# A position transform over half the columns, mirrored by VectorE, with the first gate weights prepared in the same stage

## The diff under test

The latent position transform is computed by its cosine sums for positions 0 to 256 (257 columns) and its sine sums for positions 1 to 255 (255 columns), both in one PSUM bank. VectorE then writes all 512 positions: it copies the cosine sums, subtracts the mirrored sine sums from the mirrored cosine sums into positions 257 to 511, and adds the sine sums at positions 1 to 255. The constant matrix shrinks from 2 MB to 1 MB. The second channel block uses banks b0 and b1 instead of b2 and b3. The rounding of the first gate chunk by ScalarE and its remainder by VectorE are placed between the two blocks of the Fourier stage, two pieces after each. ScalarE keeps the copies of the context part.

```diff
@@ -39,6 +39,7 @@
 EPS = 1e-5
 NEG = -1.0e30
 BW = 512
+NCOS = T_LAT // 2 + 1
 ROWS = 36
 GM = 100
 SUB = 32
@@ -91,7 +92,7 @@
         at += a.shape[1]
     consts = np.concatenate([a for _, a in parts], 1).astype(np.float32)
     c512, s512 = positions(T_LAT)
-    dft = np.stack([c512.reshape(4, P, T_LAT), s512.reshape(4, P, T_LAT)]).astype(np.float32)
+    dft = np.concatenate([c512[:, 0:NCOS], s512[:, 1:NCOS - 1]], 1).reshape(4, P, T_LAT).astype(np.float32)
     inv = np.zeros((P, 2, T))
     for g, w in enumerate(WINDOWS):
         for t0, n, _ in SEG:
@@ -143,12 +144,10 @@
         fill(("v", j), f"b{j % 2}")
     for j in range(NT):
         fill(("ab", j), f"b{j % 2}")
-    for c in range(2):
-        fill(("four", c, 1), "b2")
-        fill(("four", c, 0), "b3")
-    for c in range(2):
-        fill(("pool", c, 1), "b0")
-        fill(("pool", c, 0), "b1")
+    for part in ("four", "pool"):
+        for c in range(2):
+            fill((part, c, 1), "b0" if c else "b2")
+            fill((part, c, 0), "b1" if c else "b3")
     for u in range(2 * NT):
         fill(("S", u), "b3")
         if u >= 2:
@@ -221,7 +220,7 @@
     chunks = []
     mixer = [("fp", ktiles(w_in0, COL_FP, 512), ("fp", 3, 0)), ("k", ktiles(w_in0, COL_K, 512), ("k", 3, 0)),
              ("q", ktiles(w_in0, COL_Q, 512), ("q", 3, 0)), ("v", ktiles(w_in0, COL_V, 512), ("v", NT - 1)),
-             ("dft", dft_d.rearrange("s k p n -> p (s k) n"), ("four", 1, 0)),
+             ("dft", dft_d.rearrange("k p n -> p k n"), ("four", 1, 0)),
              (("gate", 1, 0), gate(1, 0), ("G", 4)), (("gate", 1, 1), gate(1, 1), ("G", 9)),
              (("gate", 2, 0), gate(2, 0), ("G", 14)), (("gate", 2, 1), gate(2, 1), ("G", 19)),
              ("o", ktiles(w_in0, COL_O, 512), ("o", NT - 1)),
@@ -512,6 +511,8 @@
             a = loads[name][0]
             return ring[:, a * SLOT:(a + 1) * SLOT].rearrange("p (k n) -> p k n", k=k)
 
+        dft_cols = ring[:, loads["dft"][0] * SLOT:loads["dft"][0] * SLOT + 4 * T_LAT].rearrange("p (k n) -> p k n", k=4)
+
         def loaded(eng, name):
 
             slot, n = loads[name]
@@ -604,7 +605,7 @@
                 name, src, slot, former = chunks[n]
                 if former is not None:
                     take(sp, former)
-                sp.dma_start(weights(name), src).then_inc(slot_loaded[slot], 16)
+                sp.dma_start(dft_cols if name == "dft" else weights(name), src).then_inc(slot_loaded[slot], 16)
             for k in range(KD):
                 sp.dma_start(mod_ring[:, k], mod_src(0, k)).then_inc(mod_loaded[k], 16)
                 if k == 0:
@@ -961,19 +962,19 @@
             for j in range(NT):
                 take(act, ("ab", j))
                 release(nc.scalar.copy(ab[:, j].rearrange("p c n -> p (c n)"), bank(j % 2)), ("ab", j))
+            loaded(act, ("gate", 1, 0))
             for cc_ in range(2):
-                for s in (1, 0):
-                    name = ("four", cc_, s)
-                    take(act, name)
-                    release(nc.scalar.copy(fourT[:, cc_, seg(s)], bank(gbank(name))[:, 0:SEG[s][1]]), name)
+                name = ("four", cc_, 0)
+                take(act, name)
+                release(nc.scalar.copy(fourT[:, cc_, 0:T_CTX], bank(gbank(name))[:, 0:T_CTX]), name)
+                for q in range(2 * cc_, 2 * cc_ + 2):
+                    round_piece(("gate", 1, 0), q)
             for cc_ in range(2):
                 for s in (1, 0):
                     name = ("pool", cc_, s)
                     take(act, name)
                     release(nc.scalar.activation(poolT[:, cc_, seg(s)], bank(gbank(name))[:, 0:SEG[s][1]], ACT.Copy,
                                                  scale=vecT[:, 20 + cc_:21 + cc_]), name)
-
-            round_chunk(("gate", 1, 0))
 
             def merge_gate(s):
 
@@ -1298,7 +1299,20 @@
             split_chunk("v")
             mod(2)
             ch(nc.vector.memset(ones_cols, 1.0), wait=False)
-            split_chunk(("gate", 1, 0))
+            def four_both_halves(c_):
+
+                name = ("four", c_, 1)
+                take(dve, name)
+                both = bank(gbank(name))
+                cos, sin = both[:, 0:NCOS], both[:, NCOS:T_LAT]
+                lat = fourT[:, c_, T_CTX:T]
+                ch(nc.vector.tensor_copy(lat[:, 0:NCOS], cos))
+                ch(tt(lat[:, NCOS:], lat[:, NCOS - 2:0:-1], sin[:, ::-1], ALU.subtract))
+                release(tt(lat[:, 1:NCOS - 1], lat[:, 1:NCOS - 1], sin, ALU.add), name)
+            for c_ in range(2):
+                four_both_halves(c_)
+                for q in range(2 * c_, 2 * c_ + 2):
+                    split_piece(("gate", 1, 0), q)
 
             def merge_step(s):
 
@@ -1798,20 +1812,20 @@
                     i = mm(bank(j % 2)[:, c_ * 256:(c_ + 1) * 256], zfT[:, c_, tok(j)], chan, start=True, stop=True)
                 filled(i, name)
             loaded(pe, "dft")
-            dft = weights("dft")
             for nm in (("ab", 3), ("ab", 4)):
                 was_read(pe, nm)
             for c_ in range(2):
                 name = ("four", c_, 1)
                 begin(pe, name)
-                for k in range(8):
-                    j, part = 1 + k % 4, k // 4
-                    i = mm(bank(2), ab[:, j, c_, part * P:(part + 1) * P], dft[:, 4 * part + j - 1], start=(k == 0), stop=(k == 7))
+                for part, at in enumerate((slice(0, NCOS), slice(NCOS, T_LAT))):
+                    for j in range(1, NT):
+                        i = mm(bank(gbank(name))[:, at], ab[:, j, c_, part * P:(part + 1) * P], dft_cols[:, j - 1, at],
+                               start=(j == 1), stop=(j == NT - 1))
                 filled(i, name)
                 name = ("four", c_, 0)
                 begin(pe, name)
                 for part, m in ((0, "c128"), (1, "s128")):
-                    i = mm(bank(3)[:, 0:P], ab[:, 0, c_, part * P:(part + 1) * P], const(m), start=(part == 0), stop=(part == 1))
+                    i = mm(bank(gbank(name))[:, 0:P], ab[:, 0, c_, part * P:(part + 1) * P], const(m), start=(part == 0), stop=(part == 1))
                 filled(i, name)
 
             pe.wait_ge(S["pooled_ready"], 1)
```

## The computation

```
zf4 = zf.reshape(Bn, T, B_GROUPS, B_GW)            # 4 groups of 64 channels
y_f = fftn(zf4, axes=(1, 3), norm="ortho").real.reshape(Bn, T, B_W) @ w_pb
ga, gb, gc = split(sigmoid(zg), 3)                 # zg: part of u @ w_in
out = (ga * y_a + gb * y_f + gc * y_p) @ w_out
```

## Where the time went without the edit

| | us |
|---|---|
| median of 3 runs | 960.49 (958.89 to 961.69) |
| the profiled execution | 960.32, span 958.4 |
| PE busy in the span | 862.0 (90%) |
| DVE busy | 462.7 (48%) |
| ACT busy | 294.4 (31%) |
| chain of waits: PE / DMA / DVE | 65% / 18% / 8% |
| window 208 to 224 us: PE, DVE, ACT busy | 15.16, 0.00, 1.55 |
| window 224 to 230 us: PE, DVE, ACT busy | 3.29, 1.32, 4.49 |

### Profiler output for the unedited kernel

The page is one execution under the profiler, slowest core; times in us unless marked ns, Lnnn a source line. Parts: engine busy times, 40 slices in busy tenths (PEclk is TensorE's granted clock), DMA queues, the critical chain, the costliest instruction groups (busy, mean ns, idle before and its releaser), DMA issues.

```text
span 958.4 us, 19832 instructions
## 1 busy us (share of the span) xinstructions
PE 862.0 (90%) x7522; PEld 619.6 (65%) x7522; DVE 462.7 (48%) x955; ACT 294.4 (31%) x508; POOL 248.2 (26%) x381
## 2 busy tenths in 40 slices
PE   1799989998999999998999999949999979999952
PEld 0388868865777777776666688736777635555521
DVE  3644762002273537463132589675456543465428
ACT  1442312113132313233021411262345522355314
POOL 2268810000020000000000030014556544555440
PEclk9999998899999999999999997959999989999976
DMA  9977675532060302142020431899989999999662
GB/s 308 405 259 267 244 286 188 187 131 99 12 122 23 143 12 99 44 176 88 1 88 1 183 147 44 279 369 386 409 328 407 407 408 407 407 400 407 272 225 109
DMA packets 65240, 210.30 MB, mean 219 GB/s; under 512 B 8166, under 2 KB 8556, under 8 KB 62124
## 3 DMA queue, kind: packets, MB, share of 16 engines
q1 hardware_dynamic: 51536, 175.55, 48.2%
q0 software_dynamic: 9888, 29.16, 9.2%
q10 hardware_dynamic: 3772, 5.00, 1.6%
HBM read 189.71 MB, written 19.98 MB: 219 GB/s over the span
## 4 chain that ended last, share of the span: by engine, by line
PE 65%; DMA 18%; DVE 8%; POOL 3%; ACT 2%; SPq 2%; issue 1%; ACTq 0%; DVEq 0%; POOLq 0%
PE ps L1755 26%; PE ps L2020 10%; DMA staged<-in_w_up 8%; PE ps L1668 7%; PE ps L2004 5%; PE ps L1741 5%; DMA ring<-in_w_in 2%; PE ps L1866 2%; DMA staged<-in_w_down 2%; DMA ring<-in_w_mod 2%; PE ps L1809 1%; POOL R_x L734 1%; PE ps L2047 1%; POOL R_x L733 1%; SPq L659 1%
## 5 line engine op out<-in xcount | busy, mean ns | idle before, releaser
L2020 PE MATMUL ps<-expert_w,R_p 128*32 128x256 f32 x3072 | 180.5, 387 | 14.7 <-DVE R_p L1562 13.7
L2020 PEld LDWEIGHTS ps<-expert_w,R_p 128*32 128x32 f32 x3072 | 106.8, 112 | 79.9 <-DVE R_p L1562 15.3
L1755 PE MATMUL ps<-w_hi,uT_hi 128*128 128x512 f32 x320 | 133.9, 418 | 3.3 <-DVE w_lo L1220 2.2
L1220 DVE TENSOR_TENSOR w_lo<-ring,w_hi 128x1024 fp32r<-128x1024 f32 x52 | 67.9, 1338 | 126.3 <-ACT w_hi L888 125.7
L1755 PE MATMUL ps<-w_lo,uT_hi 128*128 128x512 f32 x320 | 127.3, 398 | 0.0
L2004 PE MATMUL ps<-expert_w,R_p 128*32 128x256 f32 x1536 | 92.1, 379 | 0.7 <-ACT R_p L1084 0.7
L1051 ACT COPY expert_w<-staged 128x1024 f32 (+1 forms) x87 | 86.0, 1045 | 19.1 <-PE ps L2020 7.2
L1582 DVE COPY expert_w<-staged 128x1024 f32 x105 | 69.5, 696 | 43.5 <-PE ps L2020 19.4
L1755 PEld LDWEIGHTS ps<-w_hi,uT_hi 128*128 128x128 f32 x320 | 60.9, 190 | 20.2 <-issue 5.2
L2004 PEld LDWEIGHTS ps<-expert_w,R_p 128*32 128x32 f32 x1536 | 53.0, 110 | 30.7 <-DVE small L1616 1.1
L1755 PEld LDWEIGHTS ps<-w_lo,uT_hi 128*128 128x128 f32 x320 | 60.8, 190 | 14.3
(11 more groups left out here) (347 smaller groups left out, 1385.5 us busy)
## 6 DMA issues: line engine op xcount, KB each, us to landing
staged<-in_w_up SPq DMA_DIRECT2D x128, 512.0 KB
staged<-in_w_down SPq DMA_DIRECT2D x64, 512.0 KB
ring<-in_w_in SPq DMA_DIRECT2D x11, 2048.0 KB, 8.6
R_d<-in_w_mod SPq DMA_DIRECT2D x13, 1024.0 KB, 6.1
ring<-in_w_mod SPq DMA_DIRECT2D x8, 1024.0 KB, 20.5
y_slots<-R_s ACTq DMA_DIRECT2D x1, 4608.0 KB, 18.8
ring<-in_w_out SPq DMA_DIRECT2D x2, 2048.0 KB, 7.7
R_p<-in_w_mod SPq DMA_DIRECT2D x3, 1024.0 KB, 6.5
```

The lines of the kernel that those rows point to most:

```text
L1220: tt(lo[:, at], weights(name)[:, at], hi[:, at].bitcast(F32), ALU.subtract).then_inc(S["w_split"], 1)
L1755: i = mm(out, parts(k)[a][:, tok(j)], w[b][:, k], start=(k == 0 and a + b == 0), stop=(k == KD - 1 and b == 1))
L2020: m = mm(ps[SUB * g:SUB * (g + 1), i, 0:256], xT[i][:, SUB * k:SUB * (k + 1)], expert_w[:, k, 256 * g:256 * (g + 1)], start=(k == 0), stop ...
```

## Forecast, written ahead of the run

TensorE was taken to bound the Fourier stage: transforms end at about 216.6 instead of about 224 us, and the first gate starts at about 220.6 us, 9.5 us earlier. Predicted 951.3 us, range 947.5 to 955.0.

## On the chip

Run time went down by 0.84%.

The kernel takes 951.54 us (950.65 to 953.78, 5 runs) against 960.49 us (958.89 to 961.69, 5 runs): ratio 0.9916, 95% interval 0.9899 to 0.9933. That is a gain of 0.84%, clear of the noise. The profiled execution took 950.65 us with a span of 948.8 us, 9.6 us shorter than before. TensorE is busy for 850.3 us, 11.7 us less.

The account below looks back on a forecast made before the run.

Parts of the forecast that it names:

- Transforms: Fourier stage, 16 transform matmuls: half the columns, about 7.3 us less TensorE work; at worst a few tenths back per half.
- The second transform's wait for the copy of the first bank: Between the two transforms: the wait for the first bank's copy, 0.6 us (215.73 to 216.39), disappears.
- VectorE's mirror: Fourier stage: three VectorE operations of about 256 columns per half, some 1.3 us each half, overlapped with TensorE in the first.
- The second mirror: Behind the transforms' end at about 216.6 us: listed among the work standing before the first gate's start.
- First gate at about 220.6 us: After mirroring, last pooling matmul and ScalarE's rounding and copies: the first gate starts then, 9.5 us earlier.
- ScalarE's order behind the transforms: Between transforms and first gate: ScalarE's two rounding pieces and pool copies, in order, let the gate start about 220.6 us.
- No gain counted in the first gate: First gate, 7.35 us against 5.58 us for the second: no gain counted, up to 1.7 us possible.
- the shorter gap ahead: Ahead of the first gate: a shorter gap could give up to 1.7 us back in that gate.
- The saving travels to the end: After the mixer: the load at 547.96 us is chained behind matmuls, so the saving reaches the end, less expert-stage scatter.
- The forecast's way to a slower kernel: ScalarE waits for a gate chunk landing only by 227.7 us: first gate near 234 us, end about 964.5; slower 0.03.

Follow-up runs that it names:

- the three other variants: Changed kernel with late gate-weight preparation, 952.07 us; kernel before with only early preparation, 958.44 us; kernel before with only halving and mirror, 954.49 us.
- all seven kernels: Kernel before, changed kernel, and five variants: preparation undone (0.9918), preparation alone (0.9983), banks undone (953.09 us), halving undone (0.9975), halving alone (0.9933).
- two others: Kernel before with only the early preparation of gate weights, 958.44 us; changed kernel with the old banks, 953.09 us in one run.

## Afterwards

### Why the prediction was right, and which terms were off

The main cause of the gain is the halved column count of the latent transform. The two latent transforms, 16 matmul records each, were on the chain of waits and took 7.12 and 7.13 us; after, they took 3.69 and 3.46 us. Counted from the start of the first transform, the first gate ended at 28.80 us before and at 17.93 us after. With the full columns put back alone it ended at 24.80 us, so 6.87 of the 10.87 us hang on the columns, and the kernel took 958.39 us against 961.04 before (ratio 0.9975), where the whole change has 0.9916. With the halving alone it took 954.49 us against 961.04 (0.9933).

- **Transforms, forecast 7.3 us less if half the columns take half the time, with a few tenths back at each half at the worst.** Measured 7.10 us less, all of it on the chain.
- **The second transform's wait for the copy of the first bank, forecast 0.6 us gained.** This term was too large. During most of that wait TensorE ran the context matmuls, 0.44 us, which still stand between the transforms; it idled only 0.23 us. The interval between the two starts shrank by 3.65 us, of which 3.43 us is the first transform: 0.22 us gained. But the forecast did not see what the new banks prevent. With the old banks put back alone, the second transform waited for VectorE's mirror and the second pooling block for ScalarE, and the first gate started 2.00 us later in the stage.
- **VectorE's mirror, forecast about 1.3 us per half and hidden in the first.** Measured 1.33 us; hidden there. The second mirror, which the forecast put on the way to the gate, is not on the chain: ScalarE's order was longer.
- **First gate at about 220.6 us.** Measured 221.22 us, with a stage that began 0.26 us later. ScalarE's order behind the transforms (context copy, two rounding pieces, pool copies) was the limit, as forecast. The forecast left out the scan's first matmuls, 1.13 us between those copies and the gate. The early preparation itself is worth little here: put back behind the pooling, it cost 1.36 us in the stage, and the kernel took 952.07 us against 959.75 before, a ratio (0.9918) that can't be told from 0.9916.
- **No gain counted in the first gate, up to 1.7 us held possible.** This was the mis-sized step: the gate took 5.58 instead of 7.35 us, 1.77 us less. Of these, 1.53 us (7.35 against 5.82 us behind an equal wait) came because TensorE's granted clock stayed at 2.4 GHz where it had fallen to 1.2 GHz before, and 0.24 us because the gate followed other matmuls without a wait. The forecast linked the gain to the shorter gap ahead. For the clock that was not enough of a reason: with the preparation put back the 2.21 us gap returned and the gate still took 5.82 us at the full clock. Only where a second idle stretch of 0.56 us stood inside the pooling as well (before, and with the halving alone) did the gate take 7.35 and 7.36 us. That this second stretch is the cause is not shown: each kernel has one profiled execution.
- **The saving travels to the end.** Mostly: 10.87 us at the end of the first gate, 9.39 us at the layer-norm row load that ends the gap after the mixer, 9.6 us in the span, 8.95 us between the medians. Of the 1.48 us lost on the way to that load, 0.26 us are the later start of the stage, and 1.22 us went where the clock falls at the head transposes (20 matmuls of 128 columns behind the scan): the fall hit a gate (7.34 us) instead of the transposes.

So the time forecast, 951.3 us, is closer to the 951.54 us measured than its terms were. Two that were not counted oppose each other, 1.77 us more in the first gate and 1.22 us less at the transposes, and the interval of the ratio is alone some 3.3 us wide. The nearness to 0.24 us is luck; the mechanism, transforms that bound the stage, is not.

The forecast's way to a slower kernel, ScalarE held up by a late gate chunk, did not occur: its first rounding piece began at 213.26 us, right behind the context copy of 213.10 us.

What stays open is why the clock's fall at the head transposes hit the transposes themselves in the kernel before and with the old banks or the full columns put back, and the gate behind them in the changed kernel and in the three other variants: TensorE's idle time ahead of the transposes was the same 2.76 us in all seven kernels. Each kernel has one profiled execution, so chance is not excluded.

### What to carry to other kernels

A symmetric transform costs TensorE only half its columns if another engine can mirror; it pays in full where those matmuls are on the chain and the mirroring engine idles. Moving the reader of a PSUM bank to an engine with a longer read (1.33 us against a 0.6 us copy) needs another bank for the next block, or the read turns into a wait (0.98 us of idle here with the old banks). Preparing later weights early is worth only the wait that ends last, and the copies queued behind it on the same engine take part of that back.

### What the runs showed of the hardware

A fall of TensorE's granted clock to 1.2 GHz cost 1.53 us in the first gate (7.35 against 5.82 us behind an equal wait). In the kernel before, matmuls of 512 columns in the first gate started 0.42 us apart (230.37 and 230.79 us) in that state; after, 0.23 us apart (221.29 and 221.52 us). By the Trainium skill, page "TensorE: Matmul & The Clock Gate", section "Wait — 56ns, not 53.3ns?", the distance between the starts of back-to-back matmuls of 512 columns is 426.7 ns at the lower clock and 215.7 ns at the full one. The trace agrees with the first, and for these fp32r matmuls shows 0.23 us for the second.

The fall did not go with the longest gap alone. A 2.21 us gap ahead of the gate left the clock full in one kernel (gate of 5.82 us) and went with a fall in two (7.35 and 7.36 us) that also idled 0.56 us some 2 us earlier, each seen once. Idle stretches of 1.79 and 1.75 us inside the pooling, with none ahead of the gate, left it full in two others (5.58 and 5.57 us). The Trainium skill, the same page, section "What's actually happening", says that activity is judged in windows that run free of the program, so that where a change falls varies; no run here shows such a window.
